# A second exponential for the squared decay, square roots by fours, and the order of two norms, in a hybrid encoder layer

**Profiler page.** How to read it: one execution, slowest core, us unless ns; L and a number is a source line. 1 busy time by engine, 2 the same in 40 slices (tenths; PEclk the granted TensorE clock), 3 DMA queues, 4 the chain that set the end, 5 groups by cost and what they waited for, 6 DMA issues and landing times.

```text
span 2003.7 us, 24506 instructions; the slowest of 8 cores (1988.4 to 2003.7 us)
## 1 busy us (share of the span) xinstructions
PE 1791.1 (89%) x8168; PEld 716.1 (36%) x8168; DVE 1013.3 (51%) x1249; ACT 1074.5 (54%) x1350; POOL 359.2 (18%) x396
## 2 busy tenths in 40 slices
PE   6996656866669999999899999999999999999997
PEld 2442212311113333333333334444444444444443
DVE  3477999947884142221522352383473653535331
ACT  4668787799988788766766773121121221113010
POOL 2123654455451221121000000000000000000000
PEclk9998777978789999999999999999999999999999
DMA  8754432572227677685533355476585675664633
GB/s 180 210 155 138 141 99 90 163 188 88 77 69 205 142 155 158 146 206 147 164 89 89 88 159 180 149 225 199 146 267 168 197 230 149 204 196 145 200 108 100
DMA packets 149127, 310.98 MB, mean 155 GB/s; under 512 B 19696, under 2 KB 28016, under 8 KB 149008
## 3 DMA queue, kind: packets, MB, share of 16 engines
q1 hardware_dynamic: 119696, 228.56, 39.1%
q0 software_dynamic: 29312, 80.86, 15.7%
HBM read 263.05 MB, written 69.99 MB: 166 GB/s over the span
## 4 chain that ended last, share of the span: by engine, by line
PE 69%; DVE 10%; ACT 7%; DMA 5%; issue 4%; POOL 4%; SPq 0%; ACTq 0%; POOLq 0%; DVEq 0%
PE ps_all L483 53%; PE ps_all L770 10%; PE ps_all L731 6%; ACT arena L738 2%; DVE arena L807 2%; DMA arena<-xl_d 1%; POOL arena L827 1%; POOL arena L852 1%; DVE arena L843 1%; DMA arena<-xT 1%; DMA xl_d<-arena 1%; ACT arena L820 1%; DMA arena<-rs_d 1%; DVE arena L838 1%; DVE arena L829 1%
## 5 line engine op out<-in xcount | busy, mean ns | idle before, releaser
L483 PE MATMUL ps_all<-arena 128*128 128x512 bf16 (+1 forms) x6120 | 1460.3, 380 | 145.6 <-ACT arena L820 24.9
L483 PEld LDWEIGHTS ps_all<-arena 128*128 128x128 bf16 x6120 | 597.3, 100 | 862.5 <-issue 260.2
L738 ACT ACTIVATE arena<-ps_all 128x1024 bf16<-128x1024 f32 x512 | 507.1, 1029 | 155.6 <-PE ps_all L731 123.6
L770 PE MATMUL ps_all<-arena 128*65 128x512 bf16 x1024 | 393.8, 402 | 18.5 <-DVE arena L746 15.9
L1006 ACT ACTIVATE arena<-ps_all 128x512 f32<-128x512 f32 x176 | 105.1, 597 | 486.2 <-PE ps_all L483 485.7
L1008 DVE SCALAR_TENSOR_TENSOR arena<-arena,ps_all 128x512 f32<-128x512 f32 x176 | 120.7, 686 | 372.5 <-ACT arena L1006 371.0
L1036 POOL DMA_DIRECT2D outT<-arena x64 | 34.6, 540 | 1060.4 <-DVE arena L1034 1050.8
L731 PE MATMUL ps_all<-arena 64*128 64x512 bf16 x1024 | 185.1, 398 | 38.4 <-ACT arena L738 35.0
L1011 DVE SCALAR_TENSOR_TENSOR arena<-arena,ps_all 128x512 bf16<-128x512 f32 x176 | 120.9, 687 | 142.9 <-PE ps_all L483 139.9
L770 PEld LDWEIGHTS ps_all<-arena 128*65 128x65 bf16 x1024 | 108.5, 112 | 210.7 <-issue 151.2
L1034 DVE TENSOR_TENSOR arena<-ps_all,arena 128x512 f32<-128x512 f32 x64 | 43.7, 687 | 159.1 <-PE ps_all L483 159.0
(11 more groups left out here) (59 smaller groups left out, 964.0 us busy)
## 6 DMA issues: line engine op xcount, KB each, us to landing
arena<-wg_s SPq DMA_DIRECT2D x154, 256.0 KB, 2.9
arena<-wu_s SPq DMA_DIRECT2D x154, 256.0 KB, 3.0
arena<-wd_s SPq DMA_DIRECT2D x112, 352.0 KB, 4.6
arena<-xT SPq DMA_DIRECT2D x64, 512.0 KB, 6.5
outT<-arena POOLq DMA_DIRECT2D x64, 256.0 KB, 4.7
arena<-wo_s SPq DMA_DIRECT2D x56, 256.0 KB, 2.7
xl_d<-arena POOLq DMA_DIRECT2D x32, 256.0 KB, 4.0
gl_d<-arena POOLq DMA_DIRECT2D x32, 256.0 KB, 4.6
```

The lines of the kernel that those rows point to most:

```text
L483: return P.op("pe", lambda e: e.matmul(t.ap(n) if ap is None else ap(t), lhsT=lhsT, rhs=rhs, start=start, stop=stop), reads=reads, writes= ...
L738: P.op("act", lambda e, i=i, b=b: e.activation(out=Pb[b], in_=T2[i].ap(1024), func=AF.Exp, scale=0.125), reads=[T2[i]], writes=[("Pb", b)] ...
L770: P.op("pe", lambda e, u=u, V=V: e.matmul(O.ap(1024)[0:65, u * 512:(u + 1) * 512], lhsT=V[:, stl, :], rhs=pb[:, u * 512:(u + 1) * 512], st ...
```

**Timings so far.**

| what | value |
|---|---|
| median of three runs | 2006.09 us (2005.65 to 2009.26) |
| the profiled execution's own time | 2005.26 us |
| its span on the slowest core, 0 (all cores: 1988.4 to 2003.7) | 2003.7 us |
| TensorE busy in the span | 1791.1 us (89%) |
| VectorE busy | 1013.3 us (51%) |
| ScalarE busy | 1074.5 us (54%) |
| GpSimd busy | 359.2 us (18%) |

**Reference program.**

```python
proj = jnp.einsum('bsd,de->bse', rms_norm(h, norm_mix), w_in)   # q | k | v | lru_x | lru_gate
attn_out = block_attention(q, k, v)                              # (B, S, 512)

def rg_lru_direction(x, ...):        # forward and backward, 512 channels each
    r = sigmoid(x @ w_r + b_r)       # block diagonal
    i = sigmoid(x @ w_i + b_i)
    log_a = -8.0 * r * softplus(-lam)
    a = exp(log_a)
    inp = sqrt(-expm1(2.0 * log_a)) * (i * x)
    return associative_scan(h[t] = a[t] * h[t-1] + inp[t])

lru_out = (y_fwd + y_bwd) * gelu(gl)
mixed = concatenate([rms_norm(attn_out, g_attn), rms_norm(lru_out, g_lru)])   # 512 + 512
h = h + mixed @ w_out
h = h + (silu(u @ w_gate) * (u @ w_up)) @ w_down                 # u = rms_norm(h), d_ff 2816
```

**Modification.** In the first sequence's recurrence (`sq == 0`) the squared decay is computed on ScalarE from the gate, as a second exponential with doubled scale and bias, ahead of the first one, and no longer on GpSimd as a product. In the second sequence's recurrence GpSimd still squares, but none of the four units' square roots may start before all four squares are done (`after=squared`). In `d_out` the group of the recurrent half (channels 4 to 7 of `mx`) is normalised first and the attention half second. Eight new constants are made by one small VectorE operation at the start.

```diff
@@ -471,7 +471,7 @@
         perm_bf = cm_bf[:, 2, :]
         C_GMIX, C_GFFN, C_GQ, C_GK, C_GATT, C_GLRU = 0, 8, 16, 17, 18, 22
         C_CW, C_CB, C_BR, C_BI, C_LAM, C_EPS, C_ONE = 26, 42, 46, 54, 62, 70, 71
-        V_HBR, V_HBI, V_C1, V_Q = 0, 8, 16, 32
+        V_HBR, V_HBI, V_C1, V_C2, V_Q = 0, 8, 16, 24, 32
 
         def col(t, c):
             return t[:, c:c + 1]
@@ -508,6 +508,9 @@
         P.op("dve", lambda e: e.tensor_scalar(out=DV[:, V_C1:V_C1 + 8], in0=DV[:, V_C1:V_C1 + 8],
                                               scalar1=-4.0, scalar2=None, op0=ALU.mult),
              reads=["DVc"], writes=["DVc"])
+        P.op("dve", lambda e: e.tensor_scalar(out=DV[:, V_C2:V_C2 + 8], in0=DV[:, V_C1:V_C1 + 8],
+                                              scalar1=2.0, scalar2=None, op0=ALU.mult),
+             reads=["DVc"], writes=["DVc2"])
         P.op("dve", lambda e: e.memset(DV[:, V_Q:V_Q + 1], 0.25), writes=["DVq"])
 
         P.op("dve", lambda e: e.memset(xlp[:, 0:1], 0.0), writes=["halo"], cost=0.1)
@@ -810,6 +813,7 @@
                             cost=1.6)
                     P.op("pool", lambda e, h=h: e.tensor_copy(out=xcb[h], in_=xc[h]),
                          reads=[("xc", h)], writes=[("xcb", h)], cost=1.5)
+                squared = []
                 for u in UNITS:
                     sm, h = u
                     for q in range(2):
@@ -820,19 +824,27 @@
                             P.op("act", lambda e, GT=GT, dst=dst, bc=bc, sm=sm, cc=cc, qs=qs: e.activation(
                                 out=dst[:, qs], in_=GT.ap(), func=AF.Tanh, bias=col(DV, bc + sm * 4 + cc), scale=0.5),
                                 reads=[GT, "DVb"], writes=[(dk, u)], cost=c_act(512, 1), lat=0.25, tab="Tanh")
+                    if sq == 0:
+                        P.op("act", lambda e, u=u, sm=sm, cc=cc: e.activation(
+                            out=us[u], in_=ua[u], func=AF.Exp, bias=col(DV, V_C2 + sm * 4 + cc),
+                            scale=col(DV, V_C2 + sm * 4 + cc)),
+                            reads=[("ua", u), "DVc2"], writes=[("us", u)], cost=c_act(1024, 2), lat=0.25, tab="Exp")
                     P.op("act", lambda e, u=u, sm=sm, cc=cc: e.activation(
                         out=ua[u], in_=ua[u], func=AF.Exp, bias=col(DV, V_C1 + sm * 4 + cc),
                         scale=col(DV, V_C1 + sm * 4 + cc)),
                         reads=[("ua", u), "DVc"], writes=[("ua", u)], cost=c_act(1024, 2), lat=0.25, tab="Exp")
-                    P.op("pool", lambda e, u=u: e.tensor_tensor(out=us[u], in0=ua[u], in1=ua[u], op=ALU.mult),
-                         reads=[("ua", u)], writes=[("us", u)], cost=c_pool(1024))
+                    if sq == 1:
+                        squared.append(len(P.ops))
+                        P.op("pool", lambda e, u=u: e.tensor_tensor(out=us[u], in0=ua[u], in1=ua[u], op=ALU.mult),
+                             reads=[("ua", u)], writes=[("us", u)], cost=c_pool(1024))
                     P.op("dve", lambda e, u=u, h=h: e.scalar_tensor_tensor(
                         out=ut[u], in0=ut[u], scalar=1.0, in1=xc[h], op0=ALU.add, op1=ALU.mult),
                         reads=[("ut", u), ("xc", h)], writes=[("ut", u)], cost=1.43)
                 for u in UNITS:
                     P.op("act", lambda e, u=u: e.activation(out=us[u], in_=us[u], func=AF.Sqrt,
                                                             bias=col(DV, V_Q), scale=-0.25),
-                         reads=[("us", u), "DVq"], writes=[("us", u)], cost=c_act(1024, 1), lat=0.25, tab="Sqrt")
+                         reads=[("us", u), "DVq"], writes=[("us", u)], cost=c_act(1024, 1), lat=0.25, tab="Sqrt",
+                         after=squared)
                 for n, u in enumerate(UNITS):
                     sm, h = u
                     P.op("dve", lambda e, u=u: e.tensor_tensor(out=ut[u], in0=ut[u], in1=us[u], op=ALU.mult),
@@ -963,7 +975,7 @@
             sq, c = divmod(g, 4)
             hb = 0 if g < LATE else g % 2
             mx, h = mixb[hb], hT[hb]
-            for grp in range(2):
+            for grp in (1, 0):
                 N = misc()
                 sum_sq(N, [(mx[:, grp * 4 + j, :], ("mix", hb, grp * 4 + j)) for j in range(4)], "dve")
                 r = dc["r"] % len(rf)
```

**Estimate beforehand.** It took VectorE (150 to 400 us) and ScalarE (400 to 600 us) as bounds, TensorE only behind them. Sum: 2006 - 4 (contention) - 7 (table loads) - 1 (norms) = 1994 us; predicted 1995 us, range 1982 to 2012.

**Effect.** Run time went down by 0.72%.

The kernel takes 1990.25 us (median of 6 runs, 1989.52 to 1997.25). Against the kernel before, run beside it, the ratio is 0.9928, with a 95% interval of 0.9913 to 0.9943: about 14.4 us of 2006 us gained. The ratios here leave out disturbed runs, of which the kernel before had some (up to 2194.11 us), so they are not the quotients of the medians.

The account below looks back on a forecast made before the run.

Parts of the forecast that it names:

- the first stretch: 150 to 400 us, second sequence's projections with the first recurrence; VectorE said to be busy 230.71 of 250 us, 4 us gained.
- VectorE gets 0 to 8 us back by less contention, 4 likely: 150 to 400 us: with a third of GpSimd's work gone, VectorE was to regain 0 to 8 us, 4 likely.
- The squares lie off the busiest engine, so their own time counts little: 150 to 400 us: GpSimd's sixteen squares, 39.8 us, were said to count little themselves, at 2.5 us each.
- ScalarE goes to 218 us and stays below VectorE: 150 to 400 us: sixteen added exponentials, 20 us, were to take ScalarE from 198 to 218 of 250 us, below VectorE.
- Ten table loads, 12.8 us, of which 7 are kept: 400 to 600 us: holding the roots was to save ten ScalarE table loads of 1283 ns, 12.8 us, with 7 us kept.
- The deduction: 400 to 600 us: only 7 of 12.8 us kept, since roots start later, and VectorE's products and scans with them.
- Norms 0 to 1 us: Behind the attention: the recurrent half's norm could start while the attention half is fetched; 0 to 1 us, TensorE being full.
- The way to the other side: ScalarE's 20 us precede projections' evictions and norms, held roots lengthen four recurrence rounds by some 3 us each; about 2016 us.
- Its first term: The 4 us forecast for less contention on VectorE from 150 to 400 us.
- the other two: The 7 us forecast for fewer table loads from 400 to 600 us, and the 1 us for the norms.

**Why the prediction was right, and which of its steps missed.**

The prediction was 1995 us from a sum of 1994, range 1982 to 2012; measured were 1990.25 us. The direction and the range held. Of its steps:

**Main cause, measured.** Most of the gain comes from taking the first sequence's sixteen squares off GpSimd. With the second exponential alone the kernel took 0.9953 of the time before (9.4 us of 14.4), and with the squares done on ScalarE in the old, unchanged order of instructions it took 0.9951. With GpSimd given its sixteen products again, beside the second exponential, it took 1.0044. Where the gain shows depends on the order: in the old one the first stretch is 10.6 us shorter. In the new one that stretch is 14.3 us longer with the sixteen products put back (a wait that came with the experiment among it) than without them, so their removal there mostly pays for ScalarE's added work, and some 5 us show behind it, in the attention, where they come in this order whatever GpSimd does before. The square roots by fours alone gave the rest, 0.9971; the order of the norms alone gave 1.0004.

**"VectorE gets 0 to 8 us back by less contention, 4 likely": mis-sized.** VectorE's busy time from 150 to 400 us fell by 23 us (227.3 to 204.2, means of eight cores), nearly three times the top of that range, and the part that it stood for gained 9.4 us of the kernel's time, not 4. The convolution's step fell from 1828 to 1434 ns and an addition of the projections from 1198 to 685 ns. The prediction had taken its size from that step's 1828 ns here and 1635 ns in the second stretch. But GpSimd was busy half of the time in both (126 of 250 us, 103 of 200 us), and over the eight cores the step took 1598 to 1912 ns in the first stretch alone, so the two values didn't measure what contention costs.

**"The squares lie off the busiest engine, so their own time counts little": refuted as a rule, open in size.** With five 8-wide products for each decay beside the second exponential, 45.0 us on GpSimd's queue almost without data, and VectorE's steps fast (1438 ns), the kernel still took 1.0027, and its first stretch, up to the first exponential of the attention, was 10 us longer than without them. TensorE's waits for GpSimd rose there from 6.7 to 22.4 us (with seven products they were 12.8 us, and the cost showed in the waits for ScalarE, 60.0 for 55.6 us). GpSimd also makes the first tap and the cast of every convolution and issues the projections' stores, and these stand behind a product in its queue. The full products, 41.8 us, lengthened the stretch by 14 us, but mostly through VectorE: TensorE's waits for it rose from 13.2 to 29.5 us, those for GpSimd from 6.7 to 12.5 us. VectorE was busy 14 us longer. That points to contention as the larger way; how much of the full products' price is their time on the queue stays open. Some of both figures is a wait for the products' output tile that came with the experiment.

**"ScalarE goes to 218 us and stays below VectorE": wrong, and its price was left out of the sum.** ScalarE was busy 223 us and VectorE 204 us (means of eight cores). TensorE's waits for VectorE fell from 47.6 to 12.8 us in the changed kernel's first stretch, and its waits for ScalarE rose from 20.3 to 54.8 us. So 23 us of VectorE's time bought only 1.5 us in that stretch. In the old order of instructions a relief of 19 us (227.3 to 208.2) bought 10.6 us there: the waits for VectorE fell as far (13.6 us), those for ScalarE rose a little less (51.8 us), and those for GpSimd went from 7.4 to 0.2 us. With the second exponential alone, in the new order, 1.2 us of the gain came in the first stretch and 4.7 us behind it; the other 3.5 us of its 9.4 don't show in the one execution that was profiled. Between 150 and 390 us that kernel has 38.9 table loads a core, against 35.5 before and 36.6 with the squares on ScalarE in the old order. That the extra loads eat the first stretch's gain was not tried by itself.

**"Ten table loads, 12.8 us, of which 7 are kept": right, and near in size.** With the roots by fours alone the loads from 400 to 600 us fell by 9.5 a core, 12.2 us, the window held 111 attention exponentials where 98.9 were, and the kernel gained 5.8 us. The deduction was for the roots that start later, and they do: the recurrence's last scan came 224.1 us after the first attention exponential and not 190.0. The attention was 9.4 us shorter, the part behind it 3.7 us longer.

**"Norms 0 to 1 us": no gain was seen.** The ratio of that part alone, 1.0004 (0.9990 to 1.0018), is no change and doesn't exclude 1 us. The prediction had nothing for what the new order did with it: the attention was 2.5 us shorter, and the part behind it 6.7 us longer on all eight cores.

**The way to the other side** had ScalarE's added work delaying the projections. This price is real, 34.5 us of TensorE's waits in the changed kernel's first stretch, as much as the waits for VectorE gave back there. Together with the rest of the change it didn't turn the sign.

The forecast of the time held in part by luck. Its first term was 5 us too small, and the other two together 3 us too large. Within the first term a relief far above its range met a price that the sum put at nothing, and the gain came mostly behind the stretch for which it was forecast.

**What to carry to other kernels.**

An engine that is half idle can still set the time, if its queue is in order and short steps of the critical chain pass through it: ask what stands behind an operation there, not only how busy the engine is. Where VectorE is the bound, look for GpSimd operations that run beside its steps with two SBUF inputs: here the convolution's step took 1598 to 1912 ns on the eight cores before, 1432 to 1439 ns without the sixteen products, and 1607 to 1647 ns when they were put back. When one engine is relieved, work out which is next: here 23 us of relief met a ScalarE at 223 of 250 us, TensorE's waits moved from the one to the other, and the first stretch became 1.5 us shorter. And a run that puts a cost back by other means can reach the same time by another way; compare what the waits are for before splitting a cost between two causes.

**What the runs showed of the hardware that was not expected.**

A GpSimd product of two 128x8 f32 tiles took 354 ns on average in a row of twenty, 479 ns in rows of seven and 563 ns in rows of five, against 2612 ns for 128x1024: one 128th of the data in a seventh to a fifth of the time. GpSimd's spans are rough, but the kernel's own time follows them: 320 such products cost 3.8 per cent over the second exponential alone (1.0332 against 0.9953).
